# Layer 1's mixer: a projection job between the two halves of the new states

## The chip, the cores and the metric

The kernel runs on one core of a Trainium2 chip. The metric is the device time of one launch in microseconds (us), as the median of several runs. In the profile PE is TensorE, DVE VectorE, ACT ScalarE, POOL GpSimd and SP SyncE; a q behind a name is that engine's queue of DMA issues.

## What is computed

One inference step of a two-layer trunk, in float32, for 256 prompt tokens and for 8 sample streams of 4 new tokens each. Layer 1, where the change lies, begins with a gated linear attention of 4 heads (key width 128, value width 256):

```python
q, k, v, g, gz = jnp.split(x @ w_in_c[j], ODD_SPLITS, axis=-1)
o_c, s_c = gla_mix(q, k, v, g, gz, w_gk2[j], b_gk2[j], gnorm_c[j], s_gla[j])
mix = o_c @ w_out_c[j]
...
S = (jnp.exp(b_last[:, :, 0, :])[..., None] * S
     + jnp.einsum('bhsd,bhsv->bhdv', kb * jnp.exp(b_last - b), vb))
```

Every head reads the 8 streams' old states S (a 128x256 matrix for each stream and head), and returns the new ones. Behind the mixer come cross-attention into 256 memory tokens, whose keys and values for the prompt are projected in the kernel (w_mk, w_mv), and a mixture of 32 experts, whose weights are streamed. Layer 0 has another mixer of the same form, with value width 128.

## The kernel before

Each engine runs its own program, and semaphores order them. Around the change:

**Jobs.** The projections are cut into jobs (`plan`): one job is 8 matmuls of a 2 MB weight unit against a tile, into bank 6 or 7 in turn, and ScalarE empties it (`empty_jobs`). Those of stage "fill" aren't needed at once; the table `BETWEEN` deals them out, in their order, to places in the heads: (h, place): count. In layer 1 these are `v1` (3 tiles), `mk0` and `mk1` (2 each), `mv0` (2), `mv1` tile 0, four transposes `kt`, `mv1` tile 1.

**TensorE in a head** (`mixer` of the tensor block): jobs of place 1; wait for the decayed keys and for `state_new` of the head before; scores (L701); wait for `rms` of the head before (its norm); turned keys (L726); jobs of place 2; sums (L734); wait for `s0_in`, both halves of this head's old states; the sample's reads of them (L742); jobs of place 3; outputs (L752 to L758); jobs of place 4; new states in two halves of 4 streams (L768), between which layer 1 has a filler, `keep_warm(2, 2)` (L593, two matmuls whose result nobody reads), and a wait for `state_half`, since the second half writes the banks that VectorE reads the first from; the sum of squares (L775).

**VectorE** updates the states in place (L1363), 4 streams and then 4, and tells `state_half` and `state_new`; after ScalarE's root it norms the head's output (L1371, L1372) and tells `rms`. **GpSimd** starts the exponents of the head after next at `state_new`.

**SyncE** issues the weight units, each into one of 4 slots: unit n takes the slot of unit n - 4, and `used` waits until that unit's last job is through. In which head it does so is worked out from `BETWEEN` (`done_in_head`). In every head, in this order:

```python
while done_in_head(l, n - SLOTS) <= h:
    used(n - SLOTS)
    load_dense(n)
    n += 1
sp.wait_ge(S("state_half"), count_at("state_half", l, h + 1))
```

and then the early store (L438, 4 streams' new states), after `state_new` the late store (L440) and the prompt's state (L441); when the early store has landed the early load of the next head's old states (L444), and when the other two have, the late load (L447). Units of layer 1 in order: q, v, k, g, g1, v1, mk0, mk1, mv0, mv1, out0, out1, mq0, mq1, mo0, mo1; so out0 takes the slot of mk0, out1 that of mk1, mq0 that of mv0.

Of the kernel before, what the change touches and what calls it, by code (L numbers as in the profile page):

```python
# [59 lines left out]
def build(nc, I, O):  # L60
# [3 lines left out]
    NA, _, HEADS, DK, HDV = I["state_hgrn"].shape  # L64
# [43 lines left out]
    with ctx:  # L108
        sems = {}

        def S(name):
            if name not in sems:
                sems[name] = ctx.enter_context(nc.semaphore(name))
            return sems[name]
# [206 lines left out]
        def number(stage, name=None):  # L321

            return max(n for n, j in jobs[stage] if name is None or j[1] == name) + 1

        def part(stage, after=None, upto=None):

            lo = number(stage, after) if after else 0
            hi = number(stage, upto) if upto else number(stage)
            return [j for j in jobs[stage] if lo <= j[0] < hi]
# [2 lines left out]
        BETWEEN = [  # L332
# [4 lines left out]
        ]  # L337

        def between(l, h, place):

            lo = sum(n for at, n in BETWEEN[l].items() if at < (h, place))
            return jobs["fill", l][lo:lo + BETWEEN[l].get((h, place), 0)]

        def done_in_head(l, n):

            name = units[n][1]
            if name not in [j[1][1] for j in jobs["fill", l]]:
                return -1 if name in [j[1][1] for j in jobs["in", l]] else HEADS
            return max(h for h in range(HEADS + 1) for place in range(5) for j in between(l, h, place) if j[1][1] == name)

        GATES, QUERIES, SWISH = ("f", "gk"), ("q", "gk"), ("g", "g1")

# [14 lines left out]
        def count_at(name, l, n):  # L367

            return l * per_layer[name] + n
# [217 lines left out]
        def _(pe):  # L587
            mm, tr = pe.matmul, pe.transpose

            def keep_warm(n, bank=0, what=None):  # L590

                for _ in range(n):
                    mm(ps[:, bank, :], ones[:], X[:, 0, 0:HALF] if what is None else what, start=True, stop=True)  # L593
# [96 lines left out]
            def mixer(l):  # L690
# [4 lines left out]
                for h in range(HEADS):  # L695
# [44 lines left out]
                    for b in range(DB):  # L740
                        j, r = b % 4, b // 4
# [21 lines left out]
                    per = HALF // nv  # L763
                    for b in range(DB):
                        if l and b == DB // 2:
                            keep_warm(2, 2)
                            pe.wait_ge(S("state_half"), count_at("state_half", l, h + 1))
                        last = mm(ps[:, b // per % 2, (b % per) * nv:(b % per + 1) * nv], m["kexp"][:, b, :],  # L768
                                  m["v"][0:NS, 2, h * nv:(h + 1) * nv], start=True, stop=True)
                        if b % 4 == 3:  # L770
                            last.then_inc(S("ns_ps"), 1)
# [214 lines left out]
            for l in range(DEPTH):  # L986
                if l == 0:
                    run_jobs(("in", l))
                    pe.wait_ge(S("const_in"), 16)
                else:  # L990
                    for t in range(TT):
                        xt = jobs["xt", 3 * l][2 * t:2 * t + 2]
                        run_jobs(("xt", 3 * l), xt)
                        pe.wait_ge(S("pipe_free"), xt[-1][0] + 1)
                        run_jobs(("in", l), jobs["in", l][t:t + 1])
                    run_jobs(("in", l), part(("in", l), after="v"))
                mixer(l)
                project_out(l, MIX[l]["o"], "out", 1 + 3 * l)
                by_tile = jobs["xt", 1 + 3 * l]
                run_jobs(("xt", 1 + 3 * l), by_tile[:4])  # L1000
                run_jobs(("fill", l), between(l, HEADS, 0))
                run_jobs(("xt", 1 + 3 * l), by_tile[4:])
                attention(l)
                project_out(l, OA, "mo", 2 + 3 * l)
                moe(l)
# [5 lines left out]
        def _(act):  # L1011
# [3 lines left out]
            def load_gb(inst):  # L1015

                l, n = (inst - 1) // 3, (inst - 1) % 3
                if inst > 1:
                    act.wait_ge(S("ln_done"), 3 * (inst - 1))
                act.dma_start(GB[:, 0, :], I["ln_g"][l, n].partition_broadcast(P)).then_inc(S("gb_in"), 16)  # L1020
                act.dma_start(GB[:, 1, :], I["ln_b"][l, n].partition_broadcast(P)).then_inc(S("gb_in"), 16)
# [46 lines left out]
            def mixer(l):  # L1068
                m, dvc = MIX[l], DVC[l]
                z, tmp = m["b"], m["tmp"]  # L1070
                stage = ("in", l)
                empty_jobs(stage, part(stage, after="v" if l else None, upto=GATES[l]))

                act.wait_ge(S("pipe_free"), number(stage, GATES[l]))
                act.preload_act_table_set(EXP_AND_LN)
                st.step(fn(tmp, z, ACT.Abs))
                st.step(fn(tmp, tmp, ACT.Exp, scale=-1.0))
                st.tell(fn(tmp, tmp, ACT.Ln, bias=1.0), S("softplus"))
                if l == 0:
                    empty_jobs(stage, part(stage, after="f", upto="q"))  # L1080

                    act.wait_ge(S("amz_ready"), 1)
                    st.tell(fn(m["k"], m["k"], ACT.Exp), S("k_ready"))
                def decays(h):

                    qk, kd, dec = m["qk"][h % 2], m["kd"][h % 2], m["dec"][h % 2]
                    act.wait_ge(S("e_ready"), count_at("e_ready", l, h + 1))
                    fn(kd, kd, ACT.Exp)
                    fn(qk[:, 0:SL - 1, :], qk[:, 0:SL - 1, :], ACT.Exp)
                    fn(dec, dec, ACT.Exp)  # L1090
                    st.tell(fn(qk[:, SL - 1:, 0:SEQ], qk[:, SL - 1:, 0:SEQ], ACT.Exp), S("ex_ready"))

                def query_decays(h):
                    st.tell(fn(m["qd"], m["b"][:, h, :], ACT.Exp), S("qd_exp"))

                empty_jobs(stage, part(stage, after=QUERIES[l], upto=SWISH[l]))
                act.preload_act_table_set(EXP_AND_LN)
                decays(0)
                query_decays(0)

                empty_jobs(stage, part(stage, after=SWISH[l]))
                for h in range(HEADS):
                    empty_jobs(("fill", l), between(l, h, 1))
                    act.wait_ge(S("ktok_ps"), count_at("ktok_ps", l, h + 1))
                    fn(m["ktok"][:, 0:PT_, :], ps[:, 5 - l, 0:PT_ * P].rearrange("p (t c) -> p t c", t=PT_), ACT.Copy)
                    st.tell(fn(m["ktok"][0:NS, PT_, :], ps[0:NS, 5 - l, PT_ * P:(PT_ + 1) * P], ACT.Copy), S("ktok"))
                    empty_jobs(("fill", l), between(l, h, 2))
                    act.wait_ge(S("s_ps"), count_at("s_ps", l, h + 1))
                    st.tell(fn(m["s1"], ps[:, 3, 0:dvc * P], ACT.Copy), S("s1_ready"))
                    act.wait_ge(S("so_ps"), count_at("so_ps", l, h + 1))  # L1110
                    for r in range(2):
                        ins = fn(m["so"][:, r, :], ps[:, 4 + l, r * dvc * P:(r + 1) * dvc * P], ACT.Copy, scale=own[:, r:r + 1])
                    st.tell(ins, S("so_ready"))
                    if h + 1 < HEADS:
                        decays(h + 1)
                    empty_jobs(("fill", l), between(l, h, 3))
                    act.wait_ge(S("o_ps"), count_at("o_ps", l, h + 1))
                    for c in range(dvc):
                        ins = fn(m["sq"][:, c, :], ps[:, 4 + c, 0:NT], ACT.Square)
                    st.tell(ins, S("sq_ready"))  # L1120
                    empty_jobs(("fill", l), between(l, h, 4))
                    if h + 1 < HEADS:
                        query_decays(h + 1)
                    else:
                        act.wait_ge(S("state_new"), count_at("state_new", l, HEADS - 1))
                        load_gb(1 + 3 * l)
                    act.wait_ge(S("ss_ps"), count_at("ss_ps", l, h + 1))
                    st.tell(fn(m["rs"], ps[:, 2, P:P + NT], ACT.Ln, bias=eps[:, 0:1], scale=1.0 / (dvc * P)), S("ms_ready"))
                    st.tell(fn(m["rs"], m["rs"], ACT.Exp, scale=-0.5), S("root"))
# [541 lines left out]
```

## Time and profile before

| | us |
|---|---|
| median of 3 runs (lowest, highest) | 1682.68 (1679.38, 1684.86) |
| the profiled execution, time | 1684.79 |
| the profiled execution, span | 1683.0 |
| layer 1's mixer in it, heads 0 to 3 | 927 to 1055 |
| TensorE, busy | 1440.5 (86%) |
| VectorE, ScalarE, GpSimd, busy | 362.4, 232.5, 106.5 |
| DMA, mean rate | 319 GB/s |

The span runs from the first to the last instruction; the 1.8 us around it belong to the time. All times of rows are counted from the span's start. A matmul in float32 shows as two instructions, so a job is "x16". A row of TensorE's timeline overlaps its neighbours a little, as matmuls are pipelined; in the chain the pieces are cut so that they add up.

### The profile page before, as it was taken

To read this page: it belongs to the slowest core of one execution; us is meant where nothing else is said; L and a number is where in the kernel's file an instruction comes from. 1 tells how busy PE (TensorE), PEld (TensorE's weight loads), DVE (VectorE), ACT (ScalarE), POOL (GpSimd) and SP (SyncE) were. 2 spreads that over 40 slices of the span, in tenths; PEclk is the share of its full clock that TensorE was granted. 3 is DMA by queue.
4 is the path that set the end of the run, shared out by engine and by line. 5 is a ranking of instruction groups with operands and counts; after the bars stand their busy time and mean duration, and the time that the engine had idled before them with its cause. 6 is when DMAs were issued, how large, how long until landed. Compare 5 with 4: busy or idle time off the path is not lost.

```text
span 1683.0 us, 20924 instructions
## 1 busy us (share of the span) xinstructions
PE 1440.5 (86%) x8800; PEld 728.8 (43%) x8800; DVE 362.4 (22%) x874; ACT 232.5 (14%) x456; POOL 106.5 (6%) x189
## 2 busy tenths in 40 slices
PE   8999999999776877687899999999997667866877
PEld 6675547553322332132366555476533213321332
DVE  1145430151101110110301453401511011101104
ACT  2321211211000000000113221012110001000001
POOL 2122100010000000000003220000100000000000
PEclk9999999999977897988999999999999889888869
DMA  9333646859999999999933344468689999999995
GB/s 359 151 128 127 198 165 285 365 209 406 427 429 428 427 429 428 428 428 428 380 118 120 124 147 166 170 252 357 266 354 426 428 428 427 429 428 428 429 428 213
DMA packets 60092, 536.82 MB, mean 319 GB/s; under 512 B 5534, under 2 KB 22974, under 8 KB 26880
## 3 DMA queue, kind: packets, MB, share of 16 engines
q1 hardware_dynamic: 56704, 524.97, 75.6%
q10 hardware_dynamic: 1728, 6.29, 1.1%
q0 software_dynamic: 1600, 4.71, 0.8%
q8 instruction: 44, 0.72, 0.2%
q14 instruction: 16, 0.13, 0.0%
HBM read 523.46 MB, written 12.49 MB: 318 GB/s over the span
## 4 chain that ended last, share of the span: by engine, by line
PE 54%; DMA 42%; DVE 2%; ACT 2%; issue 1%; SPq 0%; DVEq 0%; ACTq 0%
DMA W<-in_experts 41%; PE ps L619 13%; PE ps L928 7%; PE ps L647 7%; PE ps L668 7%; PE ps L908 4%; PE ps L634 2%; PE ps L768 1%; PE ps L593 1%; PE ps L701 1%; PE ps L798 1%; PE ps L684 1%; PE ps L826 1%; PE ps L790 1%; PE ps L607 1%
## 5 line engine op out<-in xcount | busy, mean ns | idle before, releaser
L928 PE MATMUL ps<-W,scr 128*32 128x512 f32 x1536 | 235.0, 752 | 96.3 <-DMA W<-in_experts 94.3
L619 PE MATMUL ps<-XT,W 128*128 128x288 f32 x896 | 224.8, 413 | 10.7 <-DMA W<-in_first 7.9
L619 PEld LDWEIGHTS ps<-XT,W 128*128 128x128 f32 x896 | 172.1, 193 | 59.8 <-issue 8.5
L908 PE MATMUL ps<-scr,X 128*128 128x128 f32 (+1 forms) x864 | 173.2, 334 | 0.0
L1548 DVE TENSOR_TENSOR scr<-scr,ps 128x512 f32<-128x512 f32 x16 | 11.0, 688 | 720.9 <-PE ps L928 720.9
L928 PEld LDWEIGHTS ps<-W,scr 128*32 128x32 f32 x1536 | 50.1, 127 | 255.1 <-DMA W<-in_experts 148.7
L908 PEld LDWEIGHTS ps<-scr,X 128*128 128x128 f32 (+1 forms) x864 | 133.7, 210 | 59.3 <-issue 29.0
L928 PE MATMUL ps<-scr 128*32 128x512 f32 x768 | 106.4, 684 | 53.8 <-DMA scr<-in_experts 53.6
L928 PE MATMUL ps<-MEMB,scr 128*32 128x512 f32 x768 | 99.0, 654 | 26.3 <-DMA MEMB<-in_experts 26.3
L647 PE MATMUL ps<-W,MEMB 128*128 128x512 f32 x256 | 113.4, 596 | 0.5 <-ACT XT L1032 0.5
L928 PEld LDWEIGHTS ps<-scr 128*32 128x32 f32 x768 | 23.8, 119 | 130.1 <-DMA scr<-in_experts 82.0
L647 PEld LDWEIGHTS ps<-W,MEMB 128*128 128x128 f32 x256 | 47.7, 190 | 56.6 <-issue 54.8
L891 PE MATMUL ps<-scr 128*128 128x512 f32 x128 | 68.7, 644 | 1.0
L928 PEld LDWEIGHTS ps<-MEMB,scr 128*32 128x32 f32 x768 | 23.9, 115 | 87.7 <-issue 66.7
L1200 ACT ACT_TABLE_LOAD x16 | 20.5, 1283 | 274.7 <-PE ps L928 274.7
L668 PE MATMUL ps<-W,scr 128*128 128x512 f32 x128 | 55.9, 595 | 0.7 <-DVE scr L1372 0.7
L668 PE MATMUL ps<-W,XT 128*128 128x512 f32 x128 | 56.3, 595 | 0.0
L1192 ACT ACTIVATE scr<-ps 128x512 f32<-128x512 f32 x18 | 10.8, 597 | 293.2 <-PE ps L928 280.5
L1528 DVE TENSOR_TENSOR scr<-scr,ps 128x512 f32<-128x512 f32 x64 | 43.9, 686 | 20.1 <-PE ps L891 20.1
L634 PE MATMUL ps<-W,XT 128*128 128x512 f32 x96 | 42.3, 595 | 2.0 <-ACT XT L1032 1.5
L891 PEld LDWEIGHTS ps<-scr 128*128 128x128 f32 x128 | 21.9, 203 | 41.5 <-issue 27.6
L1208 ACT ACTIVATE scr<-ps 128x1024 f32<-128x1024 f32 x16 | 16.4, 1024 | 166.8 <-PE ps L928 166.8
(261 smaller groups left out, 1201.0 us busy)
## 6 DMA issues: line engine op xcount, KB each, us to landing
W<-in_experts SPq DMA_DIRECT2D x96, 2048.0 KB, 35.3
scr<-in_experts SPq DMA_DIRECT2D x48, 2048.0 KB, 35.8
MEMB<-in_experts SPq DMA_DIRECT2D x48, 2048.0 KB, 32.9
W<-in_dense SPq DMA_DIRECT2D x32, 2048.0 KB, 9.3
scr<-in_memory SPq DMA_DIRECT2D x24, 1024.0 KB, 10.8
MEMB<-in_memory SPq DMA_DIRECT2D x8, 1024.0 KB, 21.3
out_gla_s<-scr SPq DMA_DIRECT2D x8, 512.0 KB, 3.1
GB<-in_ln_g ACTq DMA_DIRECT2D x6, 512.0 KB, 3.9
```

What stands on the lines that cost most here:

```text
L593: mm(ps[:, bank, :], ones[:], X[:, 0, 0:HALF] if what is None else what, start=True, stop=True)
L607: last = tr(bank[:, k * P:k * P + ROWS[t]], X[0:ROWS[t], t, (4 * h + k) * P:(4 * h + k + 1) * P], ident[0:ROWS[t], 0:ROWS[t]])
L619: last = mm(bank[:, 0:NT], w[:, k, a:a + P], XT[:, k, :], start=(k == 0), stop=(k == KC - 1))
L634: last = mm(bank[:, :], XT[:, k, cols(c)], w[:, k, :], start=(k == 0), stop=(k == KC - 1))
L647: last = mm(bank, memT[:, k, c * P:(c + 1) * P], w[:, k, :], start=(k == 0), stop=(k == KC - 1))
L668: last = mm(ps[:, 2 * t + j, :], src[:, k, cols(t)], w[j][:, k, :], start=(k == 0), stop=(k == KC - 1))
L684: last = mm(ps[q * NS:(q + 1) * NS, 4, 0:D // 4], src[:, k, SEQ:NT], w[q // 2][:, k, q % 2 * (D // 4):(q % 2 + 1) * (D // 4)], start=(k == ...
L891: last = mm(ps[:, 7 - n % 2, :], PWT[:, cols(t)], Y[:, j * HALF:(j + 1) * HALF], start=True, stop=True)
L908: last = mm(ps[:, k // 4, (k % 4) * P:(k % 4 + 1) * P], pairs_of_x(t)[:, k // 2, :, k % 2], PG[0:ROWS[t], t, :, :].rearrange("p j c -> p ( ...
L928: last = mm(ps[j * CAP:(j + 1) * CAP, bank, :], x[:, k, j * CAP:(j + 1) * CAP], w[:, j, i, c * HALF:(c + 1) * HALF], start=(part % 4 == 0 ...
L1200: fn(SG, ps[:, 2, :], ACT.Silu).then_inc(S(f"sg{l}"), 1)
L1528: ins = tt(a, a, ps[:, bank, :], ALU.add)
```

## The change

In the table of layer 1 a new place, 5, stands between the halves of the new states. In heads 0, 1 and 2 one job is dealt to it, and place 1 of heads 1, 2 and 3, where that job was, is empty. The jobs and their order are the same: mk0 tile 1, mk1 tile 1 and mv0 tile 1 each run in the head before the one they ran in. Where place 5 has a job, the filler isn't run; in head 3 it is. `done_in_head` looks at place 5 too. ScalarE empties the job after the next head's query decays and before its root.

```diff
-            {(0, 1): 1, (0, 2): 1, (0, 3): 1, (0, 4): 1, (1, 1): 1, (1, 3): 1,
-             (2, 1): 1, (2, 3): 1, (3, 1): 1, (3, 3): 1, (3, 4): 4, (4, 0): 1},
+            {(0, 1): 1, (0, 2): 1, (0, 3): 1, (0, 4): 1, (0, 5): 1, (1, 3): 1,
+             (1, 5): 1, (2, 3): 1, (2, 5): 1, (3, 3): 1, (3, 4): 4, (4, 0): 1},
...
-            return max(h for h in range(HEADS + 1) for place in range(5) for j in between(l, h, place) if j[1][1] == name)
+            return max(h for h in range(HEADS + 1) for place in range(6) for j in between(l, h, place) if j[1][1] == name)
...
                         if l and b == DB // 2:
-                            keep_warm(2, 2)
+                            if between(l, h, 5):
+                                run_jobs(("fill", l), between(l, h, 5))
+                            else:
+                                keep_warm(2, 2)
                             pe.wait_ge(S("state_half"), count_at("state_half", l, h + 1))
...
                         load_gb(1 + 3 * l)
+                    empty_jobs(("fill", l), between(l, h, 5))
                     act.wait_ge(S("ss_ps"), count_at("ss_ps", l, h + 1))
```

## Rows read from the trace of the kernel before

**Rows 1.** Page, part 4: the chain that ended last, shares by engine.
```profile
PE 54%; DMA 42%; DVE 2%; ACT 2%; issue 1%; SPq 0%; DVEq 0%; ACTq 0%
```
**Rows 2.** Table of stretches: length, busy PE PEld DVE ACT POOL, clock, DMA, GB/s.
```profile
927.00:1055.00 128.00, 124.50 (x954) 70.52 (x952) 55.62 (x185) 30.32 (x68) 22.40 (x41) 0.97 0.41 144
```
**Rows 3.** Chain in order of time, 950 to 971 us: start, us, what.
```profile
953.08 1.91 PE ps L593 x4
955.00 1.92 PE ps L768 x8
956.92 1.17 PE ps L775 x4
958.09 6.87 PE ps L647 x16
964.95 2.04 PE ps L701 x100
966.99 0.49 PE ps L726 x3
...
968.09 1.13 PE ps L734 x4
969.22 1.00 PE ps L742 x16
```
**Rows 4.** VectorE's timeline: start, us; in brackets idle before and releaser.
```profile
956.96 1.66 DVE L1363 SCALAR_TENSOR_TENSOR scr<-scr,ps 128x256 f32<-128x256 f32 x4 [2.08 <-PE ps L768]
...
960.88 0.46 DVE L1372 TENSOR_TENSOR scr<-scr 128x288 f32<-128x288 f32 x1
```
**Rows 5.** Chain in order of time, 982 to 990 us (head 1).
```profile
982.41 3.23 PE ps L593 x4
985.64 2.25 PE ps L768 x8
```
**Rows 6.** Table of stretches, within head 1's filler.
```profile
983.00:984.00 1.00, 1.00 (x3) 0.48 (x2) 1.00 (x4) 0.00 (x0) 0.00 (x0) 0.50 0.00 0
```
**Rows 7.** TensorE's timeline, end of head 3.
```profile
1052.58 1.98 PE L593 MATMUL ps<-X,const 128*128 128x512 f32 x4 [0.58 <-DVE scr L1363]
```
**Rows 8.** SyncE's timeline, layer 1: start, us, DMA issues (one span for several).
```profile
963.96 0.38 SPq L447 DMA_DIRECT2D scr<-in_state_gla  x1
964.99 0.34 SPq L407 DMA_DIRECT2D W<-in_dense  x1
...
1020.65 0.38 SPq L440 DMA_DIRECT2D out_gla_s<-scr  x1
...
1024.19 0.38 SPq L447 DMA_DIRECT2D scr<-in_state_gla  x1
```
**Rows 9.** SyncE's timeline, layer 0, its head 1.
```profile
134.59 0.34 SPq L407 DMA_DIRECT2D W<-in_dense  x1
...
138.41 0.81 SPq L441 DMA_DIRECT2D out_hgrn_p<-scr  x1
...
145.67 0.38 SPq L447 DMA_DIRECT2D scr<-in_state_hgrn  x1
```
**Rows 10.** DMA issues, 138.4 to 138.6 us.
```profile
out_hgrn_p<-scr SPq DMA_DIRECT2D x1, 64.0 KB, 7.2
```
**Rows 11.** DMA issues, 145.6 to 145.9 us.
```profile
scr<-in_state_hgrn SPq DMA_DIRECT2D x1, 256.0 KB, 3.5
```
**Rows 12.** Table of stretches: head 0's early store on its way.
```profile
956.00:957.00 1.00, 1.00 (x6) 0.61 (x5) 0.04 (x1) 0.00 (x0) 0.00 (x0) 1.00 0.94 346
```
**Rows 13.** DMA issues, 963.5 to 964.5 us: KB each, us from issue to landing.
```profile
scr<-in_state_gla SPq DMA_DIRECT2D x1, 512.0 KB, 4.0
```
**Rows 14.** DMA issues, 1024 to 1024.5 us.
```profile
scr<-in_state_gla SPq DMA_DIRECT2D x1, 512.0 KB, 3.6
```
**Rows 15.** Table of stretches: a wait of TensorE in the experts, and after.
```profile
421.00:422.00 1.00, 0.00 (x0) 0.00 (x0) 0.00 (x0) 0.00 (x0) 0.00 (x0) 1.00 0.85 360
424.00:425.00 1.00, 1.00 (x8) 0.00 (x0) 0.00 (x0) 0.00 (x0) 0.00 (x0) 0.50 0.97 410
```

## Prediction

> **What bounds the kernel now.** I read the chain that ended last first: it is TensorE and DMA, and DMA's part is the experts' streaming [rows 1]. Then the table by stage, for the four heads of layer 1's mixer: TensorE is busy 124.5 of 128.0 us there, its clock near full, while VectorE, ScalarE and the DMA engines are idle more than half the time [rows 2]. So in this stretch time is TensorE's own work and nothing else; whatever leaves that row saves its length, and whatever makes TensorE wait adds its length. After the mixer the chain goes on through TensorE, so a shift there reaches the end. Third, the chain in order of time from head 0 into head 1 [rows 3]: first half of the new states, filler 1.91, second half 1.92, sum of squares 1.17, job (mk0, tile 1) 6.87, scores 2.04, turned keys 0.49, sums 1.13, the sample's reads of the old state at 969.22. It has no waits. Last, SyncE's own issues, since a planner ties them to the jobs.
>
> **The change, part by part.**
>
> *Filler out, job in.* In heads 0 to 2 two fillers go (1.91 at full clock, [rows 3]); the 6.87 us job moves up, its length unchanged. What the filler covered was VectorE's half update, four instructions like the second half's 1.66 [rows 4]; the job covers that too, so the wait for the half costs nothing. In head 1 the filler took 3.23 and the second half 2.25, because the granted clock was 0.50 there, the 1.2 GHz level [rows 5, 6]: such a dip costs (3.23 - 1.91) + (2.25 - 1.92) = 1.65. Head 2 has one as well, heads 0 and 3 none. What dips is the stretch of small matmuls ahead, which stays; I let one of the two dips go and keep the other, now under the job. Bounds: both stay, both go (0 to -3.3).
>
> *Cover taken from the scores.* The job stood between the second half and the scores of the next head and hid three things.
> First, VectorE's second update: it starts 0.04 after the second half and runs 1.66 [rows 4], the sum of squares hides 1.17, and TensorE starts 0.05 later: 0.58. Head 3, which has no job there, shows just this wait, 0.58 [rows 7].
> Second, the norm: it ended 960.88 + 0.46 = 961.34, that is 2.72 after the update's end T (956.96 + 1.66 = 958.62) [rows 4]. The scores now run from T + 0.05 to T + 2.09, so the turned keys wait until T + 2.77: 0.68.
> Third, the old states of the next head. Without a wait the reads would come at T + 2.77 + 0.49 + 0.61 + 1.13 = T + 5.0 (0.61 from the turned keys' end, 967.48, to 968.09; [rows 3]); before they came at T + 10.6.
> So without the third, a head gains 1.91 - 0.58 - 0.68 = 0.65.
>
> *What SyncE does with it.* A weight load waits for the last job on the unit whose slot it takes, and in each head it stands ahead of that head's state stores. mk0's last job was counted to head 1, so its load (2 MB) went out at 964.99, 0.04 after the job and behind all state traffic of head 0 [rows 8]. Now it is counted to head 0: SyncE waits for the job between the halves, issues 2 MB, and only then the early store, late store, prompt state, early load and late load, all on the same queue. The same holds for mk1 in head 1 and mv0 in head 2. Three loads move past four state transfers each. The early store itself waits for the job too, some 5 us past its state. ScalarE empties the moved job while TensorE runs the second half and the sum of squares (1.92 + 1.17), so its root isn't held up. GpSimd's exponents and VectorE's work on the scores start from T as before, with the head's remaining job ahead of their use; VectorE's update of the prompt state waits for the stores, behind that.
>
> Times in a head, from the weight load's issue: it goes out 0.04 after the job; second half 1.92, then 1.70, make T = issue + 3.58, and the reads are due at issue + 8.58. When does the late load land? Layer 0 has this order already: in its head 1 a weight load goes out at 134.59 ahead of the stores [rows 9]; the prompt state, issued 138.41, took 7.2, landing at 145.61 (11.0 after the weight load) [rows 10], and the late load, issued 145.67, took 3.5: 14.6 after it [rows 9, 11]. Its head 2 repeats that. Layer 0 has jobs to hide it under; layer 1 now has not. Layer 1's state transfers are twice as large: 0.59 MB more in the stores at 346 GB/s [rows 12] is 1.7, and its late load alone took 3.6 to 4.0 [rows 13, 14]. So 11.0 + 1.7 + 0.06 + 3.7 = 16.5, and TensorE waits 16.5 - 8.6 = 7.9 ahead of the reads, in heads 1, 2 and 3. Lower bound: layer 0's 14.6 as it is, 6.0. Upper: both stores and loads stretched by 1.7, 18.0, so 9.4. I take 7.9, since layer 1's own rows price the extra bytes.
>
> *The clock after such a wait.* No wait of 8 us within dense work is in this trace. The nearest: TensorE is idle in 421 to 422, at a clock of 1.00, and works without a gap in 424 to 425, at 0.50 [rows 15]: the half clock comes behind the wait, where there is work to slow. I take the price of one dip, 1.65, for each wait; bounds 0 (it is over when the wait is) and two dips, 3.3.
>
> *A rule that would have it otherwise.* The Trainium skill, "DMA: Bandwidth & Descriptors", section "Rules for kernel authors", advises issuing a DMA early and waiting on it late, so that compute covers it. By it three weight loads that go out 5 us earlier would cost nothing, which is rival 1. In this trace layer 0 speaks against it wherever urgent transfers stand behind the early one.
>
> **Sum.** Against the profiled execution's 1684.79 (span 1683.0 and 1.8 around it; 2.1 above the median of the runs, 1682.68): 3 x (7.9 - 0.65 + 1.65) = 26.7, less 1.65 for a dip that goes: +25. On the median, 1707.7. Its own bounds: 3 x (6.0 - 0.65) - 3.3 = +12.8 (1695) and 3 x (9.4 - 0.65 + 3.3) = +36.2 (1719).
>
> **Rivals.**
> 1. *The weight load doesn't hold the state traffic up* (it shares the engines, or goes out later than I read the planner). Then the late load lands as before: 963.96 + 4.0 = 967.96, T + 9.3, in head 0 [rows 8, 13], and 1024.19 + 3.6, 7.1 after its T (the late store goes out at 1020.65) in head 2 [rows 8, 14]. Waits 4.3 and twice 2.1 = 8.5, less 1.95, less a dip: +4.9, 1688; with bounds from +1 (three times 2.1, both dips gone) to +11 (three times 4.3, both stay). For it: DMA engines are idle most of this stretch. Against: layer 0's two heads.
> 2. *Faster: the late load lands by T + 5.* Then only the fillers count: 3 x 0.65 = 1.95 and up to 3.3 of dips, 1677 to 1681. It decides at a landing of T + 6.2: a wait of 1.2 a head, 3.6 in all, eats the 1.95 and one dip. Against: even with nothing ahead of them, the two late loads read in layer 1 landed at T + 9.3 and T + 7.1 (rival 1).
> 3. *The wait costs, the clock doesn't*: both dips go and none comes: 3 x 7.25 - 3.3 = +18.5, 1701, inside the forecast's range.
>
> **How the numbers follow.** The forecast (the weight load ahead of the states, rival 3 within it) 0.85, rival 1 0.11, rival 2 0.04. A measurement of this kernel tells 0.3%, 5 us, from no change. The forecast lies wholly above that; of rival 1 some 0.04 does; so slower 0.89, same 0.08, faster 0.03. Range 1691 to 1718: the forecast's bounds less their extreme ends, and the upper third of rival 1; what is left out is rival 2, most of rival 1 and the far tail.
>
> **What the changed profile would show.** SyncE's weight loads at about 960, then a head later each, directly ahead of the early store; early load 9 us or more after it. A new wait of TensorE, or of its weight loads, at the sample's reads of the old state, released by the state's DMA, 6 to 9 us, in heads 1 to 3. At the scores a wait of 0.6 for VectorE's update. Clock 0.50 behind each wait. Six fillers fewer. Wrong if the reads start 5 us after T, if the early load follows the early store within 5 us, or if layer 1's mixer is no longer than 128 us.

## The result, and the profile after

| | before | after |
|---|---|---|
| median, us (lowest, highest; 4 runs each) | 1683.77 (1679.38, 1686.54) | 1717.26 (1712.21, 1718.75) |
| the profiled execution, time (span) | 1684.79 (1683.0) | 1718.32 (1716.5) |
| layer 1's mixer, from head 0's scores to the output projection | 127.47 | 163.24 |
| from there to the end | 627.78 | 625.08 |

The ratio is 1.0192, with a 95% interval of 1.0174 to 1.0210: 33.5 us slower. In the profiled executions the mixer alone lost 35.8, and what stands ahead of it 0.4; what follows gave 2.7 back, and why isn't shown. Line numbers shift by 3 to 4: L771 is L768, L1367 is L1363.

The waits of TensorE in the mixer (us in total, times, the longest) have three lines that the kernel before hasn't:

```profile
PE ps L742 <- DMA scr<-in_state_gla: 28.2, 3, 9.9
...
PE ps L701 <- DVE scr L1367: 2.0, 3, 0.7
PE ps L726 <- DVE scr L1376: 1.8, 3, 0.6
```

The chain in order of time, from head 0 into head 1, to be set beside [rows 3]:

```profile
951.60 1.92 PE ps L771 x8
953.52 7.06 PE ps L647 x16
960.58 1.93 PE ps L771 x8
...
962.54 1.67 DVE scr L1367 x4
...
964.65 9.75 DMA out_gla_p<-scr
...
974.42 4.79 DMA scr<-in_state_gla
...
979.34 1.93 PE ps L742 x16
981.28 8.24 PE ps L647 x16
```

Where it went from the sum of squares straight to a job and the scores, it now leaves TensorE for 17 us. It passes through VectorE's update, which ends at T = 964.21, then through the store of the prompt's state, then through the late load of the old states. The reads, due 5.2 after T, come 15.1 after it. They and the job behind them are slow as well: 1.93 and 8.24, where they took 1.00 [rows 3] and, in the same chain of before, 7.06.

SyncE's timeline, to be set beside [rows 8], shows what stands ahead:

```profile
864.92 96.02 SPq L407 DMA_DIRECT2D W<-in_dense  x7
960.99 0.43 SPq L438 DMA_DIRECT2D out_gla_s<-scr  x1
964.22 0.39 SPq L440 DMA_DIRECT2D out_gla_s<-scr  x1
964.65 0.59 SPq L441 DMA_DIRECT2D out_gla_p<-scr  x1
972.81 0.38 SPq L444 DMA_DIRECT2D scr<-in_state_gla  x1
974.42 0.38 SPq L447 DMA_DIRECT2D scr<-in_state_gla  x1
```

Seven weight loads are issued in a row, the last of them at 960.6 (the span ends at 960.94, an issue takes 0.34). The early store is next, 0.05 after it. The early load goes out 11.8 after the early store. The DMA issues at 964.6 to 965 and at 974.3 to 974.6, with us to landing:

```profile
out_gla_p<-scr SPq DMA_DIRECT2D x1, 128.0 KB, 9.7
```

```profile
scr<-in_state_gla SPq DMA_DIRECT2D x1, 512.0 KB, 4.8
```

128 KB took 9.7, and the late load 4.8, where it had taken 4.0 [rows 13]. The table of stretches at the wait's end has the clock (after the stretch's length come the busy times; the clock is third from the end):

```profile
976.00:977.00 1.00, 0.00 (x0) 0.00 (x0) 0.00 (x0) 0.00 (x0) 0.00 (x0) 0.50 0.83 106
...
980.00:981.00 1.00, 1.00 (x12) 0.23 (x4) 0.00 (x0) 0.00 (x0) 0.00 (x0) 0.50 0.00 0
```

TensorE is idle at half clock, and at 980 works without a gap at half clock.

### The profile page after: what moved, and what is told of

The parts are those of the page before. It is cut to its first block, busy times and chain, and to the rows that moved or that the text cites. A ratio compares the mean times of both kernels' runs of the same rounds, so it can differ in the third digit from the quotient of the medians.

```text
span 1716.5 us, 20900 instructions
## 1 busy us (share of the span) xinstructions
PE 1437.3 (84%) x8788; PEld 730.2 (43%) x8788; DVE 366.6 (21%) x874; ACT 232.2 (14%) x456; POOL 106.3 (6%) x189
## 4 chain that ended last, share of the span: by engine, by line
PE 52%; DMA 43%; DVE 2%; ACT 1%; issue 1%; SPq 0%; DVEq 0%; ACTq 0%
DMA W<-in_experts 41%; PE ps L619 13%; PE ps L647 7%; PE ps L931 7%; PE ps L668 6%; PE ps L911 4%; PE ps L634 2%; DMA out_gla_p<-scr 2%; PE ps L771 1%; DMA scr<-in_state_gla 1%; PE ps L801 1%; PE ps L829 1%; PE ps L684 1%; PE ps L793 1%; PE ps L593 1%
## 5 line engine op out<-in xcount | busy, mean ns | idle before, releaser
L931 PE MATMUL ps<-W,scr 128*32 128x512 f32 x1536 | 223.3, 719 | 97.7 <-DMA W<-in_experts 95.8
L931 PE MATMUL ps<-MEMB,scr 128*32 128x512 f32 x768 | 103.8, 681 | 29.0 <-DMA MEMB<-in_experts 29.0
L647 PE MATMUL ps<-W,MEMB 128*128 128x512 f32 x256 | 120.9, 627 | 0.5 <-ACT XT L1035 0.5
## 6 DMA issues: line engine op xcount, KB each, us to landing
scr<-in_experts SPq DMA_DIRECT2D x48, 2048.0 KB, 35.8
```

The lines of the kernel that those rows point to most:

```text
L647: last = mm(bank, memT[:, k, c * P:(c + 1) * P], w[:, k, :], start=(k == 0), stop=(k == KC - 1))
L931: last = mm(ps[j * CAP:(j + 1) * CAP, bank, :], x[:, k, j * CAP:(j + 1) * CAP], w[:, j, i, c * HALF:(c + 1) * HALF], start=(part % 4 == 0 ...
```

## The experiments

Two things were to be told apart: whether the 2 MB ahead of the state traffic make the wait, or the loss of the job's cover alone; and what the clock adds. Medians are given with the ratio to the kernel before and its interval, from runs on the same chip.

### The weight loads behind the state transfers

```diff
-            return max(h for h in range(HEADS + 1) for place in range(6) ...
+            return max(h + (place == 5) for h in range(HEADS + 1) for place in range(6) ...
```

> The changed kernel, but the weight load that follows a job between the halves is counted to the next head again, as before the change; so it goes out behind that head's state transfers. Theory (the loads of the old states are late because 2 MB stand ahead of them): the wait of TensorE at the sample's reads falls from 28.2 us in three heads (9.4 each) to that of rival 1, 4.3 + 2.1 + 2.1 = 8.5, and some of the low clock goes with it: +3 to +12 us against the kernel before, so 1687 to 1696. Rival (the late load is late because the job's cover of 7 us is gone, wherever the weights stand): the wait stays above 7 us a head and the time above 1708.

Measured: 1699.92, ratio 1.0093 (1.0063 to 1.0124); 17 us of the 33 are back. Its wait:

```profile
PE ps L742 <- DMA scr<-in_state_gla: 11.1, 3, 4.0
```

The wait fell from 28.2 to 11.1, so the order on the queue made 17 us of it. The rival falls; but the theory's numbers were low as well: 8.5 was expected, and the time is 4 us above its range. TensorE's timeline, first from head 0's end into head 1:

```profile
973.03 1.93 PE L742 MATMUL ps<-scr 128*32 128x256 f32 x16 [4.02 <-DMA scr<-in_state_gla]
974.90 7.70 PE L647 MATMUL ps<-W,MEMB 128*128 128x512 f32 x16
...
985.74 3.24 PE L771 MATMUL ps<-scr 32*128 32x256 f32 x8
988.91 9.22 PE L647 MATMUL ps<-W,MEMB 128*128 128x512 f32 x16
```

A wait of 4.0 slows what is behind it as one of 9.9 does: 1.93 for the reads, then 7.70, 3.24 and 9.22 for work of 7.1, 2.0 and 7.1.

### Half of the weights ahead

Of each of the three weight loads 1 MB stays ahead of the state transfers, 1 MB goes out behind them.

```diff
-                        load_dense(n)
+                        if l and n >= UNIT[1, "out0"]:
+                            load_half(n, 0).then_inc(S("w_half"), 16)
+                            split = n
+                        else:
+                            load_dense(n)
...
                         sp.dma_start(s0[:, late], s_in[h + 1][:, late]).then_inc(S(f"s0_in{l}"), 16)
+                    if split is not None:
+                        load_half(split, 1).then_inc(S(f"w_in{split % SLOTS}"), 16)
+                        split = None
```

> The changed kernel with each of the three weight loads cut in two: 1 MB stays ahead of the state transfers, 1 MB goes out behind them. Theory (the wait goes by the bytes ahead): between the changed kernel (28.2 us of waits with 2 MB ahead) and that with none ahead (11.1), so some 19 to 21 us of waits; with the clock 1706 to 1711. Rival (it goes by the order or by the later early store, not by the bytes): waits stay at 28, 1716.

Measured: 1712.10, ratio 1.0156 (1.0136 to 1.0175), and

```profile
PE ps L757 <- DMA scr<-in_state_gla: 19.5, 3, 8.4
```

The waits are 11.1, 19.5 and 28.2 for 0, 1 and 2 MB ahead. From 1 to 2 MB the order and the later early store stay, and the wait still grows by 8.7: it goes by the bytes, as the theory has it, and the rival's 28 falls. That the two steps are even, 2.8 and 2.9 a head, is luck in part. By head:

```profile
973.12 1.94 PE L757 MATMUL ps<-scr 128*32 128x256 f32 x16 [6.36 <-DMA scr<-in_state_gla]
...
1011.87 1.94 PE L757 MATMUL ps<-scr 128*32 128x256 f32 x16 [4.69 <-DMA scr<-in_state_gla]
...
1054.46 1.93 PE L757 MATMUL ps<-scr 128*32 128x256 f32 x16 [8.44 <-DMA scr<-in_state_gla]
```

With none ahead they are 4.0, 3.8 and 3.4, with 2 MB 9.9, 9.2 and 9.1; so a MB made anything from 0.6 to 5.0. In head 2 the sums ahead of the wait took 1.96 for 1.10, which shortens it. In head 3 GpSimd's store of the memory keys goes out at 1047.16, 0.3 ahead of the late load (DMA issues at 1047.4 to 1047.7):

```profile
out_mem_k<-MEMB POOLq DMA_DIRECT2D x1, 1024.0 KB, 7.0
scr<-in_state_gla SPq DMA_DIRECT2D x1, 512.0 KB, 6.8
```

In the two heads before it the late load took 5.0 and 4.1. The time, 1712.10, lies 1 us above what was expected.

### Without the loads of the old states

```diff
-                    pe.wait_ge(S(f"s0_in{l}"), 16 + 32 * h)
+                    pe.wait_ge(S(f"s0_in{l}"), 16 if l else 16 + 32 * h)
...
-                    if h + 1 < HEADS:
+                    if l == 0 and h + 1 < HEADS:
                         sp.dma_start(s0[:, early], s_in[h + 1][:, early]).then_inc(S(f"s0_in{l}"), 16)
```

(and the late load alike; VectorE waits for the early store itself.)

> The changed kernel without the loads of the old states of heads 1 to 3 in layer 1 (these heads read what head 0 left in the buffer; the sample's outputs are wrong by that), and TensorE waits for the first head's load alone; all stores, weight loads and jobs stay. Theory (all that the change loses is the wait for these loads and its clock): TensorE has no wait at the reads, and the time is that of rival 2: 1.95 less than before for the fillers, and -3 to +4 for dips of the clock: 1679 to 1686. Rival (the cover taken from the scores and the traffic cost more than was worked out): above 1690.

Measured: 2151.2, which can't be compared, since the old states are wrong there and, with other values of the sample tokens, more experts are used: the trace has 288 loads of expert weights where the changed kernel has 192. The mixer can be compared. It took 127.60, against 127.47 before the change and 163.24 after it. TensorE's timeline at the reads:

```profile
964.83 1.13 PE L734 MATMUL ps<-scr 128*128 128x256 f32 x4 [0.68 <-ACT scr L1109]
965.89 1.07 PE L742 MATMUL ps<-scr 128*32 128x256 f32 x16
```

So the whole loss is the wait for these loads and its clock, as the theory says. The gain of rival 2 isn't there, though: 0.1 more than before, where 1.95 less was worked out, so 2.1 are missing. Two dips are in it as before (two jobs of 8.8 in place of 7.1), and a gap of 0.7 in head 1's job, whose cause isn't shown, is part of the 2.1; the small terms below say more of the rest.

### Work in the wait

The changed kernel, with nine fillers (`keep_warm(9, 5)`) ahead of the wait for the old states in heads 1 to 3. A filler is one matmul and shows as two instructions; the expectations call that a pair.

```diff
+                    if l and h:
+                        keep_warm(9, 5)
                     pe.wait_ge(S(f"s0_in{l}"), 16 + 32 * h)
```

> The changed kernel with 9 pairs of filler matmuls (some 8.6 us at full clock) ahead of the wait for the old states in heads 1 to 3 of layer 1, so that TensorE works while it would wait. Theory (the wait also halves the clock behind it; the reads took 1.93 in place of 1.00, the job behind them 7.6 to 8.5 in place of 7.06): 1.00 and 7.06 come back, 6 us less than the changed kernel, 1711; if the low clock of the new states and of the job between the halves has the same cause, 11 us less, 1706. Rival (the low clock is the load's doing or that of the small matmuls, not the wait's): no difference from the changed kernel, 1717, or longer if a filler outlasts the wait.

Measured: 1711.96, ratio 1.0162 (1.0131 to 1.0194). Of the wait 4.7 are left in three heads. The jobs behind the reads took 7.13, 7.13 and 8.22, where the changed kernel has 8.31, 8.62 and 7.68; the jobs between the halves of heads 1 and 2 stayed slow, 9.62 and 9.22. The time is 1 us from the theory's 1711, though its interval and the changed kernel's overlap. The same was then done where the wait is short, the version with the weights behind and four fillers:

```diff
+                    if l and h:
+                        keep_warm(4, 5)
                     pe.wait_ge(S(f"s0_in{l}"), 16 + 32 * h)
```

> The changed kernel with the weight loads behind the state transfers, and 4 pairs of fillers (3.5 us) ahead of the wait for the old states in heads 1 to 3. Without the fillers it was 1699.9, with waits of 3.7 a head and reads and jobs behind them slowed to 1.93 and 7.7 to 9.3. Theory (a wait of 3.7 us halves the clock as one of 9.4 does, and that is most of what this version loses): reads of 1.00 and jobs of 7.06 again, 5 to 7 us less, 1693 to 1695. Rival (the slow stretches come from the small matmuls): 1700.

Measured: 1691.74, ratio 1.0044 (1.0028 to 1.0059), against 1.0093 (1.0063 to 1.0124) without the fillers. That is 8.2 us for work whose result nobody reads. TensorE's timeline:

```profile
967.12 3.60 PE L593 MATMUL ps<-X,const 128*128 128x512 f32 x8
971.15 1.07 PE L744 MATMUL ps<-scr 128*32 128x256 f32 x16 [0.43 <-DMA scr<-in_state_gla]
972.15 7.13 PE L647 MATMUL ps<-W,MEMB 128*128 128x512 f32 x16
982.42 1.99 PE L773 MATMUL ps<-scr 32*128 32x256 f32 x8
984.34 7.13 PE L647 MATMUL ps<-W,MEMB 128*128 128x512 f32 x16
```

and the clock in nine us around the wait, first with the weights behind alone, then with the fillers:

```profile
969.00:978.00 9.00, 4.98 (x23) 2.22 (x23) 4.92 (x14) 3.27 (x7) 3.90 (x8) 0.62 0.75 296
```

```profile
967.00:976.00 9.00, 8.57 (x35) 3.66 (x34) 5.57 (x17) 3.50 (x7) 4.16 (x9) 1.00 0.76 298
```

Every job of these heads takes 7.1 and every half of the new states 2.0, the jobs between the halves too; slow are only the sums and the fillers of heads 2 and 3 (2.05 and 2.07 for 1.1, and 4.4 for 3.6). The theory holds, and the gain is larger than it said: 2.7 us for each wait of 3.7.

### Fillers out, nothing in

The kernel before, with fillers in head 3 only:

```diff
                         if l and b == DB // 2:
-                            keep_warm(2, 2)
+                            if h == HEADS - 1:
+                                keep_warm(2, 2)
```

> The kernel before, without the two fillers between the halves in heads 0 to 2 of layer 1; nothing is moved. Theory (a filler stands in the wait for VectorE's half update, 1.66 and some 0.15 of handing over, so it costs hardly more than that wait): 0.1 us a head and up to 1.3 in each of the two heads where it ran at the low clock: 1680 to 1684, the same. Rival (the filler's time on the chain is there to be saved): 1.91 + 3.23 + 3.54 = 8.7 less, 1675.

Measured: 1688.42, ratio 1.0039 (1.0021 to 1.0057): slower, so both were wrong. TensorE's timeline in head 0:

```profile
949.47 2.75 PE L769 MATMUL ps<-scr 32*128 32x256 f32 x8 [1.85 <-DVE scr L1364]
952.16 2.29 PE L776 MATMUL ps<-scr,const 128*128 128x288 f32 x4
954.24 8.60 PE L647 MATMUL ps<-W,MEMB 128*128 128x512 f32 x16
```

The wait of 1.85 is there, as the theory says, and takes the filler's place to within 0.1. But then slow work comes behind it in each of heads 0 to 2: here 2.75, 2.29 and 8.60, where the same view of the kernel before has 1.99, 1.24 and 7.03. In head 0 the filler, in a wait that exists anyway, costs 0.1 at most and is worth the clock.

### Other jobs between the halves

Four versions keep place 1's job ahead of the scores and take other jobs for place 5. The first: in heads 1 and 2 that of place 3, in head 0 that of place 4, in head 3 the four transposes.

```diff
-            {(0, 1): 1, (0, 2): 1, (0, 3): 1, (0, 4): 1, (0, 5): 1, (1, 3): 1,
-             (1, 5): 1, (2, 3): 1, (2, 5): 1, (3, 3): 1, (3, 4): 4, (4, 0): 1},
+            {(0, 1): 1, (0, 2): 1, (0, 3): 1, (0, 5): 1, (1, 1): 1, (1, 5): 1,
+             (2, 1): 1, (2, 5): 1, (3, 1): 1, (3, 3): 1, (3, 5): 4, (4, 0): 1},
```

> The job between the halves is another one: in heads 1 and 2 that of place 3, in head 0 that of place 4, in head 3 the four transposes of place 4; the job of place 1 stays ahead of the scores, and the weight loads stay behind the state transfers. Theory (the cover ahead of the reads is what must not go; a job in place of a filler is worth the filler): 1.91 in heads 0 and 3, and in heads 1 and 2 1.91 less some 1.1 that TensorE then waits for VectorE's scores: 5.4 less than before, 1677 to 1681. Rival (as without fillers: a longer stretch of small matmuls and that wait let the clock fall in heads 1 and 2, 1.7 each or more): 1681 to 1686, no gain.

Measured: 1683.97, ratio 0.9990 (0.9978 to 1.0001): no difference that can be told, as the rival has it. The same in heads 0 and 3 alone, with the jobs of heads 1 and 2 at places 1 and 3 and their fillers:

```diff
-            {(0, 1): 1, (0, 2): 1, (0, 3): 1, (0, 5): 1, (1, 1): 1, (1, 5): 1,
-             (2, 1): 1, (2, 5): 1, (3, 1): 1, (3, 3): 1, (3, 5): 4, (4, 0): 1},
+            {(0, 1): 1, (0, 2): 1, (0, 3): 1, (0, 5): 1, (1, 1): 1, (1, 3): 1,
+             (2, 1): 1, (2, 3): 1, (3, 1): 1, (3, 3): 1, (3, 5): 4, (4, 0): 1},
```

> Between the halves the job of place 4 in head 0 and the transposes of place 4 in head 3; heads 1 and 2 as before the change, but without fillers between the halves, since these heads have no job there and keep them: so fillers stay in heads 1 and 2. Nothing that covers anything is moved. Theory: two fillers of 1.91 go, 3.8 less than before, 1679 to 1682. Rival (the clock falls at other places in their stead): the same as before, 1683 to 1686.

Measured: 1685.10, ratio 1.0002 (0.9989 to 1.0015): the rival. In its profiled execution the half clock lies on head 1's fillers and on both sides of them:

```profile
981.90 2.99 PE L771 MATMUL ps<-scr 32*128 32x256 f32 x8
984.82 3.78 PE L593 MATMUL ps<-X,const 128*128 128x512 f32 x4
988.53 3.78 PE L771 MATMUL ps<-scr 32*128 32x256 f32 x8
```

Then one filler was put into the wait for VectorE's scores, 1.1 us in heads 1 and 2 of the first version:

```diff
+                    if l and 0 < h < HEADS - 1:
+                        keep_warm(1, 4)
                     pe.wait_ge(S("st_ready"), count_at("st_ready", l, TT * (h + 1)))
```

> The version with other jobs between the halves (place 3 in heads 1 and 2, place 4 in heads 0 and 3), with one pair of fillers (0.96 us) ahead of TensorE's wait for VectorE's scores in heads 1 and 2, a wait of 1.1. Theory (that version gave its gain back to dips of the clock behind long stretches of small matmuls and that wait; a filler that costs nothing takes some of them away): 1.7 to 3.4 less than that version's 1684.0, so 1680 to 1682. Rival (the dips come from the small matmuls alone and their phase): as that version, 1684.

Measured: 1679.26, ratio 0.9976 (0.9960 to 0.9991), 0.7 us under the theory's range. With head 0 as before the change:

```diff
-            {(0, 1): 1, (0, 2): 1, (0, 3): 1, (0, 5): 1, (1, 1): 1, (1, 5): 1,
+            {(0, 1): 1, (0, 2): 1, (0, 3): 1, (0, 4): 1, (1, 1): 1, (1, 5): 1,
```

> The same, but head 0 keeps its job at place 4 ahead of the new states, and has no filler and no job between the halves there but the filler pair of before. Theory (in head 0 that job, moved between the halves, left a longer stretch of small matmuls: the new states' first half took 3.22 and the job 9.25 in place of 1.92 and 7.06 in the profile of that version): head 0 without that dip, 3.4 less, against the filler of 1.91 that comes back: 1679 to 1682. Rival (the dip's place is chance): 1682 to 1685.

Measured: 1680.26, ratio 0.9975 (0.9961 to 0.9990). That lies in the theory's range, but the ratio is the same with and without the change in head 0, so nothing speaks for its reason. By the ratios both beat the kernel before by 4 us, and their medians lie 37 under the changed one's. That they beat the version without that filler isn't shown: its interval, 0.9978 to 1.0001, overlaps theirs. In the profiled executions both still have slow jobs between the halves of heads 1 and 2, 8.83 each, and the first has one more in head 0 and slow transposes in head 3.

## Why the prediction was right, and where its terms were off

The measured time lies in the range, but 0.7 under its upper end, and two of the four runs lie above that: +33.5 where +25 was forecast. So the range held narrowly. The mechanism was the one named: weight loads counted a head earlier, ahead of the stores, late loads late, TensorE waiting at the reads in heads 1, 2 and 3, the clock at half behind that. Term by term, in the profiled executions (forecast, measured):

| | forecast | measured |
|---|---|---|
| waits at the reads, three heads | 23.7 | 28.2 |
| clock, less dips of before | 3.3 | 8.4 |
| fillers saved, less the scores' and the norm's waits | -1.95 | -0.8 |
| before and behind the mixer | 0 | -2.3 |
| sum | 25 | 33.5 |

**The wait was mis-sized by 1.5 a head.** Taken from layer 0, the prompt's state was to land 12.7 after the weight load, and the late load 3.8 after that. The prompt's state landed 13.8 after it in head 0 (964.65 + 9.7 against 960.6), then 12.8 and 13.0: 0.5 more on the mean. The late load took 4.8, 5.0 and 5.3: 1.3 more. (The reads were due 0.4 later than worked out, which gives as much back.) The step that failed is the late load's price, 3.7, read in the kernel before as if that load were alone on the queue [rows 13, 14]. It wasn't. The early load of head 0, issued at 959.62 (DMA issues at 959.5 to 960), took 5.7,

```profile
scr<-in_state_gla SPq DMA_DIRECT2D x1, 512.0 KB, 5.7
```

so it landed at 965.3, 1.4 behind the late load's issue; in head 2 it landed at 1026.1, 1.9 behind it. The "nothing ahead of them" that was said against rival 2 falls with that. What differs is the lead: there the early load went out 4.3 and 2.6 ahead of the late one, here 1.4 to 1.6. That the lead sets the price is argued, not shown. In head 3 another transfer came near that the prediction hadn't looked at: GpSimd's 1 MB store of the memory keys went out at 1032.36 before the change, when the late load had landed (1024.19 + 3.6), and at 1057.30 after it, ahead of both state loads. The upper bound, which stretched stores and loads alike, gave 9.4 for the wait, and that is the mean of the three. So the larger of two well-founded values was right: a price read in one order of transfers isn't the price in another.

**The clock was mis-sized by 5.1.** One dip of 1.65 was put behind each wait. TensorE's timeline of the changed kernel has, for work that takes 7.13, 1.99 and 1.13 at full clock,

```profile
981.21 8.31 PE L647 MATMUL ps<-W,MEMB 128*128 128x512 f32 x16
...
992.66 2.64 PE L771 MATMUL ps<-scr 32*128 32x256 f32 x8
995.23 9.83 PE L647 MATMUL ps<-W,MEMB 128*128 128x512 f32 x16
...
1024.97 8.62 PE L647 MATMUL ps<-W,MEMB 128*128 128x512 f32 x16
...
1036.73 2.34 PE L771 MATMUL ps<-scr 32*128 32x256 f32 x8
1039.00 8.43 PE L647 MATMUL ps<-W,MEMB 128*128 128x512 f32 x16
...
1055.04 1.85 PE L734 MATMUL ps<-scr 128*128 128x256 f32 x4 [0.68 <-ACT scr L1109]
...
1067.81 7.68 PE L647 MATMUL ps<-W,MEMB 128*128 128x512 f32 x16
```

The reads (1.93 and twice 1.94) lost 2.8 in three heads, the jobs behind them 3.2, the new states and the jobs between the halves of heads 1 and 2 another 5.0, and the sums of head 3 0.7, which shortened the wait behind them by as much: 11.7, less the 3.3 that the two dips of before had cost. So in heads 1 and 2 there were two slow stretches, one behind the wait and one at the new states, and I had counted one. The Trainium skill, "TensorE: Matmul & The Clock Gate", section "HAM oscillation — how this bites in real kernels", describes matmul groups that begin slow after each wait for a DMA; the reads behind the three waits agree. Waits of 3.7, when filled, gave back 2.7 each and both stretches with it. Whether the second belongs to the wait stays open: in the version with the 2 MB ahead and fillers in its waits it was still there, and before the change heads 1 and 2 had it without any wait.

**The small terms.** The waits for VectorE's update and for the norm came as worked out: 2.0 and 1.8 in three heads are 0.67 and 0.60 each, 0.58 and 0.68 were said. The gain beside them was too good: the job takes 7.06 between the halves where it took 6.87, and the turned keys start 2.87 after T, not 2.77. That leaves 0.4 a head on paper, 1.1 in all, and the -0.8 that is left of the mixer's 35.8 when waits and clock are taken off is near it. In the run without state loads the job and the keys make 0.9 of the missing 2.1 and the gap 0.7; 0.5 stay open. The chain of before, read as having no waits, has one of 0.6 for ScalarE ahead of the sums (967.48 to 968.09); the prediction's sum counts it, and both kernels have it.

**The rivals.** Rival 1, that the weight loads don't hold up the states, falls by the runs with half of the weights ahead and with none: waits of 19.5 and 11.1 in place of 28.2. So the early issue costs 17 us of waiting here, because urgent transfers stand behind the early one. The Trainium skill, "DMA: Bandwidth & Descriptors", section "Rules for kernel authors", advises to issue a DMA early and to wait on it late; these runs show a case in which the early issue costs. Rival 2 needed the states by T + 6.2; they came at T + 15. Even with the weights behind them the late loads came 9.1, 8.9 and 8.4 after T, where they came 9.3, 7.6 and 7.1 after it before the change. Why they came later in two heads isn't shown. Rival 3 fell with the clock.

## What to carry to other kernels

When a planner ties loads to jobs, moving a job moves its load past whatever the queue's owner issues in between: list that queue's issues in the new order, and price each urgent one by all bytes ahead of it, not by its time in the old order. A job that covers a wait is worth the wait it covers, so look for what it hides before using it to save a filler; here it hid 0.7, 0.6 and 3.7 us a head even with the queue in its old order, against 1.9 for the filler. And try fillers in waits that exist anyway: in the two places tried against a kernel without them, for 1.9 and for 3.7 us, they cost little or nothing there and spared more in clock behind.

## What the runs showed that was not expected

- Waits of 3.7 us cost another 2.7 each in clock (1699.9 against 1691.7 with fillers in them), and waits of 1.85, where fillers had been, made the kernel 0.4% slower, with slow stretches behind the wait in each of the three heads.
- The clock also falls where TensorE has no gap: at 983 us of the kernel before it was busy for the whole stretch and at 0.50 [rows 6], after a run of small matmuls. Taking fillers of 1.9 out around such stretches, with jobs in their place, gave nothing that could be measured in two versions (ratios 0.9990 and 1.0002).
- Transfers on one queue behind a 2 MB load aren't served strictly one after the other. The early store of the changed kernel, 0.05 behind the weight load, took 11.8, the late store, issued 3.2 later, 7.3, so the later landed first, at 971.5 against 972.8.
